# Gate jobs by token halves, set between quarters of the sample states' read-out, in an RWKV-7 step kernel

**Trace summary.** One profiled execution on the slowest core, in us unless ns is written; L12 is line 12 of the kernel. 1 busy time (PEld: TensorE's weight loads), 2 busy tenths in 40 slices (PEclk: granted clock), 3 DMA queues, 4 the chain that ended last, 5 costly groups with the idle time before them and its releaser, 6 DMA issues.

```text
span 1391.4 us, 33530 instructions
## 1 busy us (share of the span) xinstructions
PE 1353.4 (97%) x14880; PEld 1315.9 (95%) x14880; DVE 898.6 (65%) x1170; ACT 659.8 (47%) x893; POOL 29.3 (2%) x28
## 2 busy tenths in 40 slices
PE   6999998999999899999999999999999999999998
PEld 4899997989889899999999999999999999999997
DVE  6855257696976578576555666756777756655552
ACT  3534236364645556454444434434544444543443
POOL 0000002020210000000000000000000000000000
PEclk8999999999999989999999999999999999999999
DMA  4323200000032214775555455444555455545551
GB/s 130 110 92 112 77 1 4 3 3 3 3 44 49 71 33 137 205 228 181 193 185 182 160 171 159 155 151 153 182 183 177 157 182 176 172 153 183 176 158 65
DMA packets 178704, 172.41 MB, mean 124 GB/s; under 512 B 22656, under 2 KB 176584, under 8 KB 178562
## 3 DMA queue, kind: packets, MB, share of 16 engines
q1 hardware_dynamic: 178562, 170.28, 39.2%
HBM read 165.09 MB, written 5.18 MB: 122 GB/s over the span
## 4 chain that ended last, share of the span: by engine, by line
PE 92%; DVE 4%; ACT 2%; issue 1%; SPq 0%; DMA 0%; ACTq 0%; DVEq 0%
PE ps L1095 56%; PE ps L601 11%; PE ps L681 7%; PE ps L646 4%; PE ps L630 1%; PE ps L848 1%; PE ps L1120 1%; PE ps L857 1%; PE ps L694 1%; PE ps L800 1%; PE ps L996 1%; DVE wkv_P1T L2023 1%; PE ps L922 1%; PE ps L838 1%; PE ps L762 1%
## 5 line engine op out<-in xcount | busy, mean ns | idle before, releaser
L1287 ACT ACTIVATE w_hi<-w_raw 128x1024 fp32r<-128x1024 f32 x256 | 257.3, 1053 | 421.2 <-PE ps L1095 417.3
L1764 DVE TENSOR_TENSOR w_lo<-w_raw,w_hi 128x1024 fp32r<-128x1024 f32 x256 | 302.3, 1223 | 53.9 <-ACT w_hi L1287 53.7
L1095 PE MATMUL ps<-hidden_hi,w_hi 128*128 128x256 f32 (+1 forms) x1024 | 297.7, 291 | 0.1
L1095 PE MATMUL ps<-xs_hi,w_hi 128*128 128x256 f32 (+1 forms) x1024 | 296.4, 289 | 0.0
L1095 PE MATMUL ps<-hidden_lo,w_hi 128*128 128x256 f32 (+1 forms) x1024 | 295.9, 289 | 0.0
L1095 PE MATMUL ps<-xs_lo,w_hi 128*128 128x256 f32 (+1 forms) x1024 | 295.6, 289 | 0.0
L1095 PE MATMUL ps<-hidden_hi,w_lo 128*128 128x256 f32 (+1 forms) x1024 | 294.5, 288 | 0.0
L1095 PE MATMUL ps<-xs_hi,w_lo 128*128 128x256 f32 (+1 forms) x1024 | 294.2, 287 | 0.0
L1095 PEld LDWEIGHTS ps<-hidden_hi,w_hi 128*128 128x128 f32 x1024 | 193.1, 189 | 2.2 <-DVE hidden_lo L2467 1.7
L1095 PEld LDWEIGHTS ps<-hidden_lo,w_hi 128*128 128x128 f32 x1024 | 192.9, 188 | 0.3
L1095 PEld LDWEIGHTS ps<-xs_hi,w_hi 128*128 128x128 f32 x1024 | 192.8, 188 | 0.2
(11 more groups left out here) (372 smaller groups left out, 1961.8 us busy)
## 6 DMA issues: line engine op xcount, KB each, us to landing
w_raw<-in_ffn_w SPq DMA_DIRECT2D x128, 1024.0 KB, 5.3
w_raw<-in_rwkv_w_rkv SPq DMA_DIRECT2D x12, 1024.0 KB, 5.7
w_raw<-in_rwkv_w_o SPq DMA_DIRECT2D x8, 1024.0 KB, 5.0
x_rows<-in_x_prompt SPq DMA_DIRECT2D x4, 512.0 KB, 5.3
smp_state_rows<-in_state_wkv SPq DMA_DIRECT2D x8, 256.0 KB, 6.9
out_wkv_sample<-smp_state_out SPq DMA_DIRECT2D x8, 256.0 KB
out_y_prompt<-y_rows SPq DMA_DIRECT2D x4, 512.0 KB
pool_w_whole<-in_pool_w SPq DMA_DIRECT2D x1, 1024.0 KB, 8.0
```

What stands on the lines that cost most here:

```text
L1095: mm = nc.tensor.matmul(bank(j, m)[:, 0:w], wt[:, k, m * P:(m + 1) * P], xt, start=(k == 0 and wt is wh and xt is xh), stop=(k == KT - 1 a ...
L1287: act(WHI[b][:, 4 * e:4 * e + 4], RAW[u % 2][:, 4 * e:4 * e + 4], ACT.Copy).then_inc(whi_half, 1)
L1764: tt(WLO[b][:, ks], RAW[u % 2][:, ks], WHI[b][:, ks].bitcast(F32), SUB).then_inc(wlo_half, 1)
```

**Timings so far.**

| what | before |
|---|---|
| time, median of 3 (lowest to highest) | 1392.38 us (1392.26 to 1392.65) |
| the profiled execution's own time | 1393.49 us |
| its span in the profile | 1391.4 us |
| PE busy | 1353.4 us, 97% |
| DVE busy | 898.6 us, 65% |
| ACT busy | 659.8 us, 47% |
| PE's share of the chain that ended last | 92% |

**Reference program.**

```python
g = jax.nn.sigmoid(xg @ g1) @ g2
...
S, y = wkv7_scan(wkv_prev, r_h, decay, k_h, v_h, -kk, kk * a_h)
mu = jnp.mean(y, axis=-1, keepdims=True)
var = jnp.mean(jnp.square(y - mu), axis=-1, keepdims=True)
y = ((y - mu) * lax.rsqrt(var + GN_EPS)).reshape(B, T, D) * gn_w + gn_b
bonus = jnp.sum(r_h * k_h * r_k, axis=-1, keepdims=True) * v_h
y = (y + bonus.reshape(B, T, D)).astype(x.dtype)
out = (y * g) @ w_o
```

**Change tried.** A gate job now makes two channel tiles for one token half instead of one channel tile for both halves; jobs 0 to 3 are the first half, 4 to 7 the second. `GY` becomes four jobs, GY0 to GY3, of two channel groups each. PE's order goes from gate0-7, YT, GY, A0 to gate0-3, GY0, gate4, GY1, gate5, YT, GY2, gate6, GY3, gate7, A0. ACT and DVE evict in the same pieces, and ACT's first two splits of the output weights (`act_wo_part`) move ahead of them.

```diff
-            def gate(m):
-                j, cols = js(f"gate{m}"), slice(m * P, (m + 1) * P)
+            def gate(n):
+                j, e = js(f"gate{n}"), n // 4
+                toks = slice(e * TH, (e + 1) * TH)
...
-                for n, (w, x) in enumerate(parts):
-                    for e in range(2):
-                        mm = nc.tensor.matmul(bank(j, e)[:, 0:TH], w, x[:, e * TH:(e + 1) * TH], start=(n == 0), stop=(n == 3))
+                for half in range(2):
+                    m = 2 * (n % 4) + half
+                    cols = slice(m * P, (m + 1) * P)
...
+                    for q, (w, x) in enumerate(parts):
+                        mm = nc.tensor.matmul(bank(j, half)[:, 0:TH], w, x, start=(q == 0), stop=(q == 3))
...
-            for m in range(KT):
-                gate(m)
+            def state_part(e):
+                j, gs = js(f"GY{e}"), (2 * e, 2 * e + 1)
+                wait_free(pe, j)
...
+            for n in range(4):
+                gate(n)
+            state_part(0)
+            gate(4)
+            state_part(1)
+            gate(5)
             pe_turn_y(pe, TILES - 1, js("YT"))
...
+            state_part(2)
+            gate(6)
+            state_part(3)
+            gate(7)
             pe_out_unit(pe, "A0")
...
+            for n in range(4):
+                gate(n)
+            act_root_squares(eng, TILES - 1)
             act_wo_part(eng, 0, 0)
+            state_part(0)
+            gate(4)
             act_wo_part(eng, 0, 1)
+            state_part(1)
+            gate(5)
             for k in range(KT):
                 high(0, k)
...
             def gated(h, k):
-                wait_emptied(eng, js(f"gate{k}"))
+                wait_emptied(eng, js(f"gate{4 * h + k // 2}"))
...
-            for k in range(KT):
+            for k in range(2):
+                gated(0, k)
+            state_part(0)
+            for k in range(2, 6):
+                gated(0, k)
+            state_part(1)
+            for k in range(6, KT):
                 gated(0, k)
             dve_wo_part(eng, 0, 0)
             dve_wo_part(eng, 0, 1)
             for k in range(KT):
                 low(0, k)
-            for k in range(KT):
+            state_part(2)
+            for k in range(4):
                 biased(1, k)
...
+            state_part(3)
+            for k in range(4, KT):
+                biased(1, k)
```

More of the change, by code:

```diff
@@ L64 @@
 SMP_JOBS = ("s0t0", "s0t1", "s0t2", "s0t3", "Q", "M", "tV", "tBK", "bonus", "P2", "XT2", "gate0", "gate1", "gate2", "gate3",
-            "gate4", "gate5", "gate6", "gate7", "YT", "GY", "A0", "tG", "A1", "U", "A2", "YU", "A3", "smean", "SS0", "A4",
+            "GY0", "gate4", "GY1", "gate5", "YT", "GY2", "gate6", "GY3", "gate7", "A0", "tG", "A1", "U", "A2", "YU", "A3", "smean", "SS0", "A4",
             "svar", "A5", "SS1", "SS2", "A6", "A7", "SS3", "TO0", "B0", "B1", "TO1", "TO2", "B2", "B3", "TO3", "B4", "B5",
@@ L909, in square @@
                 mm.then_inc(filled, 2)
-            def gate(m):
-                j, cols = js(f"gate{m}"), slice(m * P, (m + 1) * P)
+            def gate(n):
+                j, e = js(f"gate{n}"), n // 4
+                toks = slice(e * TH, (e + 1) * TH)
                 wait_free(pe, j)
-                if m == 0:
+                if n == 0:
                     pe.wait_ge(gate_hi, 7)
@@ L917, in gate @@
                 stack = slice(0, 3 * (LG - P))
-                parts = ((G2H[:, cols], GHH), (G2H[:, cols], GHL[:, 0, :]), (G2L[:, cols], GHH),
-                         (G2X[stack, cols], GHX[stack, :]))
-                for n, (w, x) in enumerate(parts):
-                    for e in range(2):
-                        mm = nc.tensor.matmul(bank(j, e)[:, 0:TH], w, x[:, e * TH:(e + 1) * TH], start=(n == 0), stop=(n == 3))
+                for half in range(2):
+                    m = 2 * (n % 4) + half
+                    cols = slice(m * P, (m + 1) * P)
+                    parts = ((G2H[:, cols], GHH[:, toks]), (G2H[:, cols], GHL[:, 0, toks]), (G2L[:, cols], GHH[:, toks]),
+                             (G2X[stack, cols], GHX[stack, toks]))
+                    for q, (w, x) in enumerate(parts):
+                        mm = nc.tensor.matmul(bank(j, half)[:, 0:TH], w, x, start=(q == 0), stop=(q == 3))
                 mm.then_inc(filled, 2)
@@ L977, in pe_samples @@
             square("XT2", SM["P2"], SM["XT"])
-            for m in range(KT):
-                gate(m)
-            pe_turn_y(pe, TILES - 1, js("YT"))
[L982 to L998, removed]
+            def state_part(e):
+                j, gs = js(f"GY{e}"), (2 * e, 2 * e + 1)
+                wait_free(pe, j)
+                if e == 0:
+                    wait_emptied(pe, js("tV"))
+                    wait_emptied(pe, js("s0t3"))
+                for g in gs:
+                    for p in range(2):
+                        n = 2 * g + p
+                        mm = nc.tensor.matmul(bank(j, 1)[p * HD:(p + 1) * HD, g * NS:(g + 1) * NS],
+                                              SM["UV"][NS:2 * NS, n * HD:(n + 1) * HD], SM["NT"][NS:2 * NS, p, g, :],
+                                              start=True, stop=True)
+                for g in gs:
+                    for b in range(NB):
+                        for p in range(2):
+                            ch = slice(p * HD, (p + 1) * HD)
+                            out = bank(j, 0)[ch].rearrange("p (x a n) -> p x a n", x=2, a=KT)
+                            mm = nc.tensor.matmul(out[:, :, g, b * DS:(b + 1) * DS], S0T[b // 2][ch, g, b % 2, :],
+                                                  SM["AR"][ch, g, :, b * DS:(b + 1) * DS], start=True, stop=True)
+                mm.then_inc(filled, 2)
@@ L999, in pe_samples @@
+            for n in range(4):
[4 more added lines that the diff above has]
+            gate(5)
+            pe_turn_y(pe, TILES - 1, js("YT"))
+            state_part(2)
+            gate(6)
+            state_part(3)
+            gate(7)
             pe_out_unit(pe, "A0")
-            wait_emptied(pe, js("GY"))
+            for e in range(4):
+                wait_emptied(pe, js(f"GY{e}"))
             j = js("tG")
@@ L1446, in state_rows, with gate, state_part @@
                 act_copy_out(eng, js(f"s0t{q}"), S0T[q][:].rearrange("p (e g) b v -> p e (g b v)", e=2), both(js(f"s0t{q}")))
-            def gate(m):
-                act_copy_out(eng, js(f"gate{m}"), halves(GG[:, m, :]), both(js(f"gate{m}"), TH))
+            def gate(n):
+                e, m = n // 4, 2 * (n % 4)
+                act_copy_out(eng, js(f"gate{n}"), GG[:, m:m + 2, e * TH:(e + 1) * TH], both(js(f"gate{n}"), TH))
+            def state_part(e):
+                j, gs = js(f"GY{e}"), slice(2 * e, 2 * e + 2)
+                wait_filled(eng, j)
+                act(SM["GT"][:, gs], bank(j, 1)[:, 0:KT * NS].rearrange("p (a b) -> p a b", a=KT)[:, gs], ACT.Copy)\
+                    .then_inc(emptied[j % 4], 1)
             for q in range(4):
@@ L1468, in act_samples @@
             act_centred_squares(eng, TILES - 1)
[L1469 to L1474, removed]
             def high(h, k):
@@ L1478, in high @@
                 act(GHI[:, k, 256 * h:256 * h + 256], R[:, k, 256 * h:256 * h + 256], ACT.Copy).then_inc(gn_hi, 1)
+            for n in range(4):
+                gate(n)
+            act_root_squares(eng, TILES - 1)
             act_wo_part(eng, 0, 0)
+            state_part(0)
+            gate(4)
             act_wo_part(eng, 0, 1)
+            state_part(1)
+            gate(5)
             for k in range(KT):
                 high(0, k)
-            j = js("GY")
-            wait_filled(eng, j)
-            act(SM["GT"][:], bank(j, 1)[:, 0:KT * NS].rearrange("p (a b) -> p a b", a=KT), ACT.Copy).then_inc(emptied[j % 4], 1)
+            act_turned_y(eng, TILES - 1, js("YT"))
+            state_part(2)
+            gate(6)
+            state_part(3)
+            gate(7)
             def masked_uv(q):
@@ L2182, in dve_samples, with state_part @@
             dve_scale(eng, TILES - 1)
-            for k in range(KT):
+            need("DC")
+            def state_part(e):
+                j, gs = js(f"GY{e}"), slice(2 * e, 2 * e + 2)
+                wait_emptied(eng, j, 0)
+                kinds = bank(j, 0).rearrange("p (x a n) -> p x a n", x=2, a=KT)[:, :, gs]
+                nc.vector.tensor_copy(R[:, gs, tok], kinds[:, 1])
+                tt(A["GT"][:, gs], A["GT"][:, gs], kinds[:, 0], ADD).then_inc(emptied[j % 4], 1)
+            for k in range(2):
[5 more added lines that the diff above has]
+            for k in range(6, KT):
                 gated(0, k)
@@ L2225, in dve_samples @@
             wait_filled(eng, js("YU"))
-            wait_emptied(eng, js("GY"))
+            for e in range(4):
+                wait_emptied(eng, js(f"GY{e}"))
             tt(R[:, :, tok], R[:, :, tok], s8(js("YU")), ADD).then_inc(emptied[js("YU") % 4], 2)
```

**Forecast.** It took TensorE to bound the kernel where the change acts. A0's 5.05 - 2.85 = 2.2 us off 1392.4 us gave 1390.2 us; allowing for a partial clock fall, likeliest 1390.3 us, range 1389.3 to 1394.5 us.

**After the run.** About level: a run takes 0.21% more time than it did.

The changed kernel took 1394.91 us against 1392.24 us for the kernel before (medians of 16 executions each), a ratio of 1.0021 with a 95% interval of 1.0012 to 1.0030: slower by 1.7 to 4.2 us. One of the changed kernel's executions took 2673.05 us at a granted clock of 1.000, for a reason that nothing here shows, and is left out of the ratio; without it the median is 1394.78 us. The profiled execution took 1395.3 us, its span is 1392.8 us.

A forecast was written before the change was run, and what follows sets the result against it.

The forecast's parts named there:

- What bounds the stage: From the gate jobs on, TensorE matmuls form the whole chain of waits; A0's last operand is ready four microseconds early.
- The step that failed: In the read-out, gate jobs between quarters leave no thin stretch as long as before, so the clock holds through A0.
- The saving on A0: First output-projection job: at the held clock it takes 2.85 us instead of 5.05 us, saving 2.2 us on the path.
- A quarter of the read-out: State read-out, split by the moved gate jobs: each quarter takes about 10.12 / 4 = 2.5 us.
- The other side: Clock falls in the first quarters, four gate jobs cost 1.0 us more each, A0 stays slow: about 1396.4 us; chance 0.14.

The follow-up runs named there:

- run 11: No run label: <kept> says the read-out before the change "had run 11 us without a break", a verb and a duration; that read-out took 11.17 us.

**Why the prediction was wrong.**

The main cause: the new order did not keep TensorE's granted clock at 1.00, and set dense work (matmuls of 272 columns) where the clock was low. Of the second half's four gate jobs, which now stand between the quarters of the read-out, three ran at a granted clock of 0.50 to 0.51 and took 2.04 to 2.11 us instead of 1.0 us; with the one that kept the full clock, the four took 7.46 us, where four gate jobs at the full clock had taken 4.0 us (1.0 us each, as the spacing of the gate evictions shows). With the old order alone put back, and the finer jobs kept, the kernel took 1392.3 us, as before the change (ratio 1.0002, 0.9992 to 1.0012), against 1394.91 us with the new one.

- **What bounds the stage.** PE, as forecast: in the changed kernel it is busy for all of the 32 us from the first gate job to the end of A0, the first job of the output projection, and A0's data are ready nine microseconds early (504.1 us, A0 starts at 513.2). DVE and ACT stayed off the path, which is PE alone over these 32 us.
- **The step that failed.** The prediction argued that no thin stretch, one of matmuls of few columns, was now as long as the one in which the clock had fallen, so that the clock would hold through A0. It fell twice instead of once: soon after the second quarter of the read-out began (0.60 on average in that quarter), and again as the third of these gate jobs began (0.50 to 0.51 for 10 us). One gate job of 1.2 us after 2.3 us of read-out did not hold it, though the read-out before the change had run 11 us without a break. With half of the state matmuls left out, and the gates where the change puts them, the granted clock was 1.00 over the whole 15.2 us to the end of A0, A0 took 2.85 us and the kernel 1382.6 us. What it takes to hold the clock stays open: with 64 dense matmuls added to the read-out no stretch of its thin matmuls was longer than 1.4 us, as in the run with half of them, and about as much dense work or more stood between them, and yet the clock fell once.
- **The saving on A0** was forecast as 2.2 us. A0 went from 5.05 to 3.82 us, so 1.2 us; the clock came back only halfway through it, at 515.2 us.
- **What paid for it.** The gate jobs went from 9.87 to 12.97 us (+3.10), the transposes from 2.01 to 2.83 us (+0.82), the read-out from 11.17 to 12.31 us (+1.14). With A0's -1.23 us the stage grew from 28.11 to 31.93 us, +3.82 us in the profiled pair, and +3.74 us in a second pair of profiles. The medians differ by 2.67 us, less than the stage, since the end of the kernel gave 1.3 to 1.4 us back: in both profiles of the kernel before the clock fell once more over its last matmuls (4.2 us for the two groups of them), in both of the changed kernel it stayed at 1.00 (2.6 us). The stage and the end together are 2.5 and 2.4 us more. Why the clock held at the end is not shown; it also held there with the old order put back (1.00).
- **A term that was missing.** A gate job takes 1.20 to 1.21 us after the read-out and 1.01 us after a matmul of its own shape, at a clock of 1.00 in both cases. Four such places are 0.8 us that stay at the full clock; the kernel before has one, ahead of A0, so the change adds some 0.6 us, an estimate. It was not in the sum.
- **A term that was mis-sized.** A quarter of the read-out was put at 2.5 us whatever the clock. Its 64 state matmuls take 1.97 us at full clock and 3.52 us at half. The read-out before the change was itself half slow (0.51 over the last 5.85 of its 10.12 us), so the fall cost more than A0 showed, and a quarter that comes into a slow stretch loses too.
- **The other side** was named: the clock falls anyway, the four gate jobs take 1.0 us more each, and A0 stays slow, 1396.4 us. That is the mechanism that came. The time was lower, since one gate job kept the full clock, A0 got part of its own back and the end of the kernel ran faster; the losses of the transposes and the read-out were not in its sum. Slower by over 2.8 us was given a chance of 0.14, and 2.67 us lies at the edge of that; the range ended at 1394.5 us, 0.4 us short.

Over the timed executions the mean granted clock points the same way, but does not settle the amount. The windows that lie on one side of a fall or a rise read 1.00 or 0.50 to 0.51; if 1.00 and 0.50 are taken as the only values, 2 x (1 - mean) x span is an estimate of the time at 0.50: 40.5 us on average in 15 executions of the changed kernel, 38.3 us in 26 of the kernel before, 37.3 us in 10 with the old order put back. The first two differ by 2.2 us with a standard error of 1.7 us.

**What to carry to other kernels.**

Where the granted clock falls while PE is busy, look at what the matmuls in that stretch are, not only at gaps: here it was 0.50 for 8.1 us in which PE had no gap, and 1.00 over the same jobs with half of their thin matmuls, those of few columns, left out. Setting dense jobs between thin ones did not hold the clock here: it fell twice instead of once, and the dense jobs then sat in the slow stretch and paid for it, 2.04 to 2.11 us for a gate job instead of 1.20 us. The kernel lost less with the thin work in one block and the dense work away from it (1392.3 us against 1394.91 us). Look at the whole execution too: the stage lost 3.8 us and the kernel 2.7 us, since the clock had also changed far behind the stage. And one profile is one sample of where the clock falls; compare such orders by medians and by more than one profile.

**What the runs showed of the hardware.**

- The read-out's matmuls of 64x64 by 8 columns ran slower at the lower granted clock: 64 of them took 1.97 us at 1.00 and 3.52 us at 0.50, 31 and 55 ns each (the changed kernel).
- The granted clock was low in stretches where PE was busy without a gap (in the changed kernel 8.1 us busy of 8.1 us from 505.0 to 513.1 us, at 0.50).
- The place of the fall differed between two executions of one program. In the kernel before, it came at 503.4 us in one profile (1.00 before it, 0.51 after), more than five microseconds after the read-out began at 498.1 us, and by 498.5 us in the other (0.50 after), within four microseconds of its beginning at 495.0 us.
- A gate job, eight matmuls of up to 128x128, took 0.2 us more right after the 64x64 matmuls of the read-out: 1.20 to 1.21 us, in the run with half of its state matmuls left out, against 1.01 us for the same job after an added matmul of its own shape, both at a clock of 1.00.
